# Four modulation quads in other places of a two-layer hybrid step, and sums of squares on GpSimd

### What is the reference?

```python
# per layer l, for the 128 context tokens and the 256 latent tokens
# six vectors of 1024 for each of the two conditions:
sc1, scl1, gc1, sc2, scl2, gc2 = ada_mod(cond, ada_w[l], ada_b[l])   # silu(cond) @ w + b, w: 1024 x 6144
x = x + gc1 * mixer_l(rmsnorm(x, norm_mix[l]) * (1 + scl1) + sc1)
x = x + gc2 * hier_moe(rmsnorm(x, norm_ffn[l]) * (1 + scl2) + sc2)   # 16 experts, top 2
# mixer 0: windowed attention and gated linear attention; mixer 1: RWKV-7, both directions
# rmsnorm(x) = x / sqrt(mean(x*x) + eps) * w
```

### Which lines change?

Quads 8 and 9 leave the end of the first mixer for router 0, where 10 and 11 were. Quad 10's first tile is multiplied at the end of the first expert block, its other three at the start of the recurrent layer, and its turn comes after the LoRA products there. Quad 11 goes into router 1. Two tiles without content enter the front of the stream and are released with the use of the next tile; the ring's positions stay aligned by them. The sum of squares: GpSimd adds chunks 0 to 6 and two products remain (that of the sum and that of chunk 7). The copy of the conditions at the start of the output block goes. The first products of the recurrent layer wait for each weight tile when it is first read, no longer for all four at the start.

```diff
-FRONT = ("q0", "q1", "q2", "AQ1", "AQ23", "q3", "q4a", ..., "q7", "GG2", "q8", "q9")
-LATE_QUADS = (10, 11)
+FRONT = ("q0", "q1", "q2", "AQ1", "AQ23", "none", "none2", "q3", "q4a", ..., "q7", "GG2")
...
+AT_LATE = {8: AT_OUT + N_OUT, 9: AT_OUT + N_OUT + QUAD}
+AT_MOE0 = AT_OUT + N_OUT + 2 * QUAD
+AT_LATE[10] = AT_MOE0 + N_MOE
+AT_RKV = AT_LATE[10] + QUAD
...
+AT_LATE[11] = AT_WO + 4
+AT_MOE1 = AT_LATE[11] + QUAD
...
         def first_rows(pe, at, rhs, ready, chunk_ready):
-            for j in range(4):
-                tile_in(pe, at + j)
             for k in range(KC):
                 pe.wait_ge(chunk_ready, k + 1)
                 for m in range(8):
+                    if k == 0 and m % 2 == 0:
+                        tile_in(pe, at + m // 2)
+                    if k == 0 and m == 7:
+                        pe.wait_ge(s_row, 11)
...
-        LATE_BANKS = {10: (5, 7), 11: (1, 1)}
+        LATE_BANKS = {8: (5, 7), 9: (1, 1), 10: (7, 5), 11: (5, 7)}
...
                     if u == 4:
-                        quad(3, (0, 1), used=1)
+                        quad(3, (0, 1), used=3)
...
                 gates(3)
-                quad(8, (0, 1), used=1)
                 step(3)
-                quad(8, (2, 3))
-                ada_pe_turn(pe, 8)
-                quad(9)
-                ada_pe_turn(pe, 9)
...
         def mixed_out_pool(pool):
-            pool.tensor_copy(SC_L..., SC...).then_inc(s_late, 1)
-            pool.wait_ge(s_late, 1)
+            pass
...
             def route_pe(pe):
                 if l == 0:
-                    pe.wait_ge(s_late, 1)
-                    late_tile(pe, 10, 0)
+                    late_tile(pe, 8, 0)
+                else:
+                    late_tile(pe, 11, 0)
                 pe.wait_ge(s_oqs, 1)
                 pe.matmul(bank(7), ones, SQS, start=True, stop=False)
                 pe.wait_ge(s_oq, KC)
                 pe.matmul(bank(7), ones, SQ[:, KC - 1, :], start=False, stop=True).then_inc(s_nss, 1)
-                if l == 0:
-                    for j in range(1, QUAD):
-                        late_tile(pe, 10, j)
+                for j in range(1, QUAD):
+                    late_tile(pe, (8, 11)[l], j)
...
                 def square_sums_pe(pe):
-                    for m in range(KC):
-                        pe.wait_ge(s_sq, norm * KC + m + 1)
-                        mm = pe.matmul(bank(0), ones, SQ[:, m, :], start=m == 0, stop=m == KC - 1)
-                    mm.then_inc(s_ss, 1)
+                    if l == 0:
+                        pe.wait_ge(s_fa, 6)
+                        late_tile(pe, 10, 0)
+                    pe.wait_ge(s_tq, KC - 2)
+                    pe.matmul(bank(0), ones, SQS, start=True, stop=False)
+                    pe.wait_ge(s_sq, norm * KC + KC)
+                    pe.matmul(bank(0), ones, SQ[:, KC - 1, :], start=False, stop=True).then_inc(s_ss, 1)
+
+                def squares_pool(pool):
+                    for m in range(1, KC - 1):
+                        pool.wait_ge(s_sq, norm * KC + m + 1)
+                        if m >= 2:
+                            pool.wait_ge(s_tq, m - 1)
+                        pool.tensor_tensor(SQS, SQ[:, 0, :] if m == 1 else SQS, SQ[:, m, :], ALU.add).then_inc(s_tq, 1)
...
             # recurrent layer, first block, TensorE
+                for j in range(1, QUAD):
+                    late_tile(pe, 10, j)
                 first_rows(pe, AT_RKV, XM[0], s_pj, s_xk)
```

More of the change, by code:

```diff
@@ L59 @@
 N_MOE = NE * 6
-FRONT = ("q0", "q1", "q2", "AQ1", "AQ23", "q3", "q4a", "GG", "q4b", "q5", "GV", "GV2", "q6", "q7", "GG2", "q8", "q9")
-LATE_QUADS = (10, 11)
+FRONT = ("q0", "q1", "q2", "AQ1", "AQ23", "none", "none2", "q3", "q4a", "GG", "q4b", "q5", "GV", "GV2", "q6", "q7", "GG2")
 def front_tiles():
@@ L79 @@
 AT_AQ1, AT_AQ23, AT_GV, AT_GG, AT_GG2 = (FRONT_AT[name] for name in ("AQ1", "AQ23", "GV", "GG", "GG2"))
-AT_LATE = AT_OUT + N_OUT
-AT_MOE0 = AT_LATE + QUAD * len(LATE_QUADS)
-AT_RKV = AT_MOE0 + N_MOE
+AT_LATE = {8: AT_OUT + N_OUT, 9: AT_OUT + N_OUT + QUAD}
+AT_MOE0 = AT_OUT + N_OUT + 2 * QUAD
+AT_LATE[10] = AT_MOE0 + N_MOE
+AT_RKV = AT_LATE[10] + QUAD
 AT_LORA = AT_RKV + 8
@@ L85 @@
 AT_WO = AT_RKV + 14
-AT_MOE1 = AT_WO + 4
+AT_LATE[11] = AT_WO + 4
+AT_MOE1 = AT_LATE[11] + QUAD
 N_TILES = AT_MOE1 + N_MOE
@@ L329, in first_rows @@
                                    start=k == 0, stop=k == KC - 1)
+                    if k == m == 0:
+                        mm.then_inc(w_used, 1)
                     if k == KC - 1:
@@ L417, in ada_dve, with late_rows_of @@
                                                op0=ALU.add, op1=ALU.mult))
-        SC_L, ROWS_L = area(27509, KC * 32, k=KC, c=32), area(27509 + KC * 32, 512, b=2, n=256)
-        s_late = sem("late_cond_copied")
-        LATE_BANKS = {10: (5, 7), 11: (1, 1)}
+        ROWS_L, ROWS_T = area(29500, 512, b=2, n=256), area(24320, 256)
+        LATE_BANKS = {8: (5, 7), 9: (1, 1), 10: (7, 5), 11: (5, 7)}
+        def late_rows_of(q):
+            return ROWS_T if q == 10 else ROWS_L[:, q % 2, :]
         def late_tile(pe, q, j):
@@ L430, in late_tile @@
                 for g in range(QUAD):
-                    mm = pe.matmul(bank(b, 256)[32 * g:32 * g + 32], SC_L[:, k, :], w[:, a, g, :],
+                    mm = pe.matmul(bank(b, 256)[32 * g:32 * g + 32], SC[:, k, :], w[:, a, g, :],
                                    start=k == 0, stop=k == KC - 1)
@@ L437, in late_rows @@
             act.wait_ge(s_ada, q + 1)
-            act.activation(ROWS_L[:, q % 2, :], bank(LATE_BANKS[q][0], 256), ACT.Copy).then_inc(s_row, 1)
+            act.activation(late_rows_of(q), bank(LATE_BANKS[q][0], 256), ACT.Copy).then_inc(s_row, 1)
         def late_turn(pe, q):
@@ L443, in late_turn @@
             pe.wait_ge(s_row, q + 1)
-            pe.transpose(bank(b, P, 256), ROWS_L[:, q % 2, 0:P], ident).then_inc(w_used, 1)
-            pe.transpose(bank(b, P, 256 + P), ROWS_L[:, q % 2, P:2 * P], ident).then_inc(s_turn, 1)
+            rows = late_rows_of(q)
+            mm = pe.transpose(bank(b, P, 256), rows[:, 0:P], ident)
+            if q != 10:
+                mm.then_inc(w_used, 1)
+            pe.transpose(bank(b, P, 256 + P), rows[:, P:2 * P], ident).then_inc(s_turn, 1)
         def late_dve(dve, q):
@@ L561, in _ @@
                         sp.dma_start(ZVG[h, g, r, 0:2], zgla[r][h]).then_inc(s_zin, 16)
-                stream(sp, AT_OUT + RING)
+                stream(sp, AT_OUT + RING - 1)
                 sp.wait_ge(s_zin, 64)
@@ L971, in _ @@
                         ada_dve(dve, 6 + s)
-                for q in (8, 9):
-                    ada_dve(dve, q)
             @block.scalar
@@ L1149, in _ @@
                 outs(3)
-                for q in (8, 9):
-                    ada_act(act, q)
                 act.wait_ge(s_kv_out, 32)
@@ L1228, in products @@
                                    start=k == 4, stop=k == 3)
+                    if m == 0 and k == 4:
+                        mm.then_inc(w_used, 1)
                 return mm
@@ L1280, in mixed_out_pool @@
         def mixed_out_pool(pool):
-            pool.tensor_copy(SC_L.rearrange("p k c -> p (k c)"), SC.rearrange("p k c -> p (k c)")).then_inc(s_late, 1)
-            pool.wait_ge(s_late, 1)
+            pass
         SQ, SQS, RSD = area(14443, KC * T, k=KC, t=T), area(0, T), area(T, T)
@@ L1376, in moe_block @@
             (s_rw, s_lg, s_m, s_ex, s_mk, s_rk, s_gu, s_silu, s_hid, s_dn, s_acc, s_ord, s_nss, s_nrs, s_nxn, s_nma, s_nmd,
-             s_lt, s_ltt, s_ht, s_hr, s_sl, s_sct, s_cnt, s_pf, s_tp, s_tf, s_wr) = router_sems = tuple(lent(tag + n) for n in (
+             s_lt, s_ltt, s_ht, s_hr, s_sl, s_sct, s_cnt, s_pf, s_tp, s_tf, s_wr, s_tq) = router_sems = tuple(lent(tag + n) for n in (
                 "router_weights_in", "logits_ready", "router_max_ready", "router_exps_ready", "assignment_ready",
@@ L1382, in moe_block @@
                 "slots_ready", "token_rows_sorted", "largest_count_ready", "first_selections_ready",
-                "first_tokens_ready", "first_tokens_stored", "router_factors_in"))
+                "first_tokens_ready", "first_tokens_stored", "router_factors_in", "tail_squares_added"))
             BY_DVE = (2, 4, 6)
@@ L1465, in route_pe @@
                 rows_of(0)
-                if l == 0:
-                    pe.wait_ge(s_nrs, 1)
-                    late_turn(pe, 10)
+                pe.wait_ge(s_nrs, 1)
+                late_turn(pe, (8, 11)[l])
                 pe.wait_ge(s_lt, 1)
@@ L1477, in route_pe @@
                     for j in range(QUAD - 1):
-                        late_tile(pe, 11, j)
+                        late_tile(pe, 9, j)
                 pe.wait_ge(s_rw, 32)
@@ L1485, in route_pe @@
                 if l == 0:
-                    late_tile(pe, 11, QUAD - 1)
+                    late_tile(pe, 9, QUAD - 1)
                 pe.wait_ge(s_hr, 3)
@@ L1495, in route_pe @@
                     if l == 0 and k == 3:
```

(35 more changed lines are left out.)

### What does the profiler show before the change?

How to read it: one execution, slowest core, us unless ns; L and a number is a source line. 1 busy time by engine, 2 the same in 40 slices (tenths; PEclk the granted TensorE clock), 3 DMA queues, 4 the chain that set the end, 5 groups by cost and what they waited for, 6 DMA issues and landing times. The chain is left out here.

```text
span 1517.6 us, 41452 instructions
## 1 busy us (share of the span) xinstructions
PE 1405.3 (93%) x17824; PEld 895.8 (59%) x17824; DVE 555.1 (37%) x1405; ACT 515.1 (34%) x1162; POOL 319.8 (21%) x349
## 2 busy tenths in 40 slices
PE   6999989989999999899988888898888899999997
PEld 3655655555555555455567777777754655555553
DVE  2153222621121114712136666667624411111126
ACT  3354321321121111311356766776422221121112
POOL 0055200100000001100155777766310200000010
PEclk9999999999999999999999999999999999999999
DMA  9736574899999999032100000000033699999991
GB/s 393 287 132 254 197 308 159 315 376 393 372 378 369 377 379 389 29 118 104 56 4 6 6 6 5 6 5 6 6 142 129 256 348 376 370 378 372 374 389 65
DMA packets 54326, 327.53 MB, mean 216 GB/s; under 512 B 6711, under 2 KB 10295, under 8 KB 19257
## 3 DMA queue, kind: packets, MB, share of 16 engines
q1 hardware_dynamic: 44720, 292.67, 49.9%
q0 software_dynamic: 5248, 19.01, 3.2%
q10 hardware_dynamic: 4232, 14.04, 2.4%
HBM read 303.53 MB, written 22.16 MB: 215 GB/s over the span
## 5 line engine op out<-in xcount | busy, mean ns | idle before, releaser
L1681 PE MATMUL ps<-ring,arena 128*64 128x256 f32 x2048 | 243.8, 386 | 6.3 <-ACT arena L1796 5.2
L1681 PEld LDWEIGHTS ps<-ring,arena 128*64 128x64 f32 x2048 | 142.3, 138 | 97.0 <-issue 36.3
L1691 PE MATMUL ps<-ring,arena 128*32 128x128 f32 x4096 | 131.9, 275 | 0.0
L1885 DVE TENSOR_TENSOR arena<-arena,ps 64x256 f32<-64x256 f32 (+1 forms) x128 | 40.6, 358 | 249.1 <-ACT arena L1802 249.1
L1717 PE MATMUL ps<-ring,arena 128*64 128x512 f32 x512 | 129.8, 605 | 0.0
L1801 ACT ACTIVATE arena<-ps 64x256 f32<-64x256 f32 x64 | 24.1, 377 | 308.7 <-PE ps L1681 308.7
L1691 PEld LDWEIGHTS ps<-ring,arena 128*32 128x32 f32 x4096 | 106.1, 110 | 26.5 <-issue 25.2
L1935 POOL DMA_INDIRECT arena<-moe_rows,arena x12 | 11.4, 953 | 522.2 <-DMA moe_rows<-arena 519.1
L1809 ACT ACTIVATE arena<-ps 32x256 f32<-32x256 f32 x128 | 47.8, 374 | 160.4 <-PE ps L1717 159.3
L1900 DVE COPY arena<-ps 64x512 f32<-64x512 f32 x64 | 44.0, 688 | 109.0 <-PE ps L1717 108.3
L1723 PE MATMUL ps<-ring,arena 128*32 128x256 f32 x1024 | 71.3, 388 | 0.0
(11 more groups left out here) (369 smaller groups left out, 2445.7 us busy)
## 6 DMA issues: line engine op xcount, KB each, us to landing
ring<-wstream SPq DMA_DIRECT2D x268, 1024.0 KB, 7.7
moe_rows<-arena ACTq DMA_DIRECT2D x28, 384.0 KB, 6.8
arena<-moe_tokens POOLq DMA_DIRECT2D x12, 512.0 KB, 6.2
arena<-wfirst SPq DMA_DIRECT2D x3, 1024.0 KB, 17.3
moe_rows<-arena ACTq DMA_DIRECT2D x4, 512.0 KB
XT<-xT SPq DMA_DIRECT2D x2, 768.0 KB, 5.2
consts<-cst SPq DMA_DIRECT2D x1, 1488.0 KB, 23.5
yT<-HT SPq DMA_DIRECT2D x3, 384.0 KB, 3.2
```

What stands on the lines that cost most here:

```text
L1681: mm = pe.matmul(bank(h, 256)[HD * x:HD * x + HD], TOKE[:, k, 0:MANY], w[:, kk, x, :], start=k == 0, stop=k == KC - 1)
L1691: mm = pe.matmul(bank(2 + h, P)[FEW * x:FEW * x + FEW], TOKE[:, k, MANY:CAP], w[:, kk, x // 2, x % 2 * P:x % 2 * P + P], start=k == 0, sto ...
L1885: hid = dve.tensor_tensor(x, x, bank(b, GU - 256 if b > 1 else 256)[HD:P], ALU.mult)
```

### How fast was the old version?

| | before |
|---|---|
| median of 3 runs | 1526.4 us (1525.79 to 1526.54) |
| profiled execution, its own time | 1519.41 us |
| profiled execution, span | 1517.6 us |
| granted TensorE clock, mean | 0.983 |
| TensorE busy | 1405.3 us, 93% |
| VectorE / ScalarE / GpSimd busy | 37% / 34% / 21% |
| DMA moved | 327.53 MB, mean 216 GB/s |

### What was expected?

TensorE, busy 93% of the span, was taken as the bound where work taken off it runs last. Savings of 10.9 + 2.6 + 1 + 1.5 - 1 = 15 us gave 1511.4 us, range 1506.5 to 1516.5.

### Faster or slower?

Run time went down by 0.94%.

The kernel took 1511.3 us (median of 4 runs, 1510.55 to 1512.9) against 1526.1 us before (4 runs, 1524.56 to 1526.54): ratio 0.9906, 95% interval 0.9889 to 0.9923, or 12 to 17 us less. In two later sessions the kernel before scattered from 1518.69 to 1530.9 us (25 runs), so single spans of the profile must be compared stage by stage. The kernel after was timed in the first session only. An experiment's distance from it is therefore given twice: between the medians, and between the ratios to the kernel before of the same session.

The account below looks back on a forecast made before the run.

Parts of the forecast that it names:

- the end of the first mixer: Last scan step to output product: without the quads the output product starts near 213.7, about 10.9 us saved.
- The strongest way to slower: Weight ring starves at quad 3, fourth recurrent tile and router 1; weight stream bounds first mixer's end: 1531 us; slower 0.02.
- The end of the first expert block: Layer 0's expert tail: GpSimd adds the squares, two products remain, and the end comes about 2.6 us sooner.
- the end of the second expert block: Layer 1's expert tail: squares come every 0.9 us, so GpSimd lags; about 1 us saved.
- The recurrent start: Start of the recurrent layer: three tiles of quad 10, 2.8 us, fill TensorE's 5.62 us gap; 2 us back.
- The turn of the quad moved here: Recurrent layer: the turn of quad 10 costs 0.5 us, taken off the 2 us expected back there.
- Router 1: First tile delays the sum by 1.07 us, but logits waited 3.00 us for their weights anyway; counted as zero.
- The ring shortened by two empty tiles: First mixer: quad 3's last tile is issued near 103.6, wanted at 108.5, landing takes 4.7 to 7.7; about 1 us lost.

### Why was the prediction right in the total, and where its parts were off?

It forecast 1511.4 us, and the kernel took 1511.3. The agreement to a tenth is luck: single executions of the kernel before scatter over 12 us, and of the six terms of the sum some were too small and some too large, one by 1.2 to 1.8 us.

**The main cause is the end of the first mixer, where two quads of modulation products no longer stand between the last scan step and the output product.** The prediction said that the quads stood there one behind the other, with ScalarE's copies, the turns and waits for their weight tiles, and that 10.9 us would go: 1.9 us of half a quad ahead of the step, the rest behind it. The stretch from the value products to the output product fell from 76.8 us (77.4 in a second trace) to 65.6: 11.3 to 11.8 us. (In two experiments that left this stretch as the change has it, it took 65.9 and 67.4 us. In the second of these the first 32 passes of the value products ran at a granted clock of 0.62 and took 5.36 us instead of 3.67.)

With the whole chain of two quads put back into the changed kernel, without any wait for tiles, the stretch took 74.0 us and the kernel 1519.3 us, so about 8 us are the chain itself. Of the other 2.8 to 3.3 us, waits for the last quad's tiles account for 2.1 to 2.2 (0.68 and 1.42 us in the first trace before, 0.76 and 1.42 in the second); they were not removed alone, and about 1 us stays open. With TensorE's products alone put back, 7.1 us of them, the output product came only 4.8 us later, as 2.3 us ran beside ScalarE's last eviction, store and table load; 1.7 us came back by a clock that stayed up, which leaves 3.1. The whole chain costs 8 us where the products alone cost 3.1. TensorE waits for the copies and additions between the quads (0.50, 0.27 and 0.50 us), and the chain ends in a copy by ScalarE, whose store and table load then run behind the products and not beside them: 2.6 us from the last quad product to the next block, against 0.33 with the products alone. The clock did not stay up behind it either: 0.58 from 225 to 229 us, against 1.00 at the same place with the products alone (221 to 225).

**The strongest way to slower, a ring that starves and a mixer's end bound by its weight stream, did not occur.** The DMA share of 1.01 before (213 to 217 us) came with loads for tiles that the quads used and for later stages, which is read from the order of the stream and was not tested. With the quads gone the share is 0.00 just before the block that needs the output weights (209 to 213 us), and no output tile is waited for. At the fourth recurrent tile a weight load waited 0.48 us in the kernel after, while TensorE's products ran on; in router 1 no tile was waited for.

**The end of the first expert block**, forecast 2.6 us sooner by letting GpSimd add the squares, gave 2.6 to 2.9: 23.55 and 23.20 us became 20.65, and 20.60 with GpSimd's sums as the only change.

**The step that failed is the end of the second expert block, forecast 1 us sooner.** It came 0.2 to 0.8 us later: 15.76 and 15.77 us became 15.94, and 16.09 to 16.56 in other kernels with the change. The prediction took the cost of one of GpSimd's additions, 1.0 us, but not the time from one to the next: six take 6.70 us with their semaphores, 1.1 us each, against a square every 0.89 us. Nor did it count what the idle time does: TensorE stands idle for 3.04 us, and its two products then take 2.47 us at a granted clock of 0.63, where the same two take 1.56 us at the end of the first expert block. The Trainium skill, GPSIMD Engine Reference, "3.1 Elementwise — side-by-side cycle accounting", measures a two-input addition at about half of VectorE's speed on a larger tile. The trace agrees in kind: 997 ns on GpSimd against 550 ns for VectorE's addition of the same 128 x 384 squares in the output block.

**The recurrent start**, forecast 2 us sooner because three tiles of a quad fill TensorE's idle time and keep the clock up, gave 2.1 to 2.3: the first 64 products took 43.78 and 43.60 us before and 41.51 after (41.44 to 41.98 in three other kernels with the filler). With all four tiles moved ahead of the gap they took 43.42 us and the clock fell to 0.50. With GpSimd's sums alone, and the gap as it was, they took 42.99 in one trace, which leaves some 0.7 us unexplained. The prediction read a clock of 0.55 over the first 17 passes; the windows of the kernel before show 0.50 from 626 to 630 us and a mean of 0.67 from 626 to 634, so the clock rose again within those passes. TensorE: Matmul & The Clock Gate, in the Trainium skill, under "What's actually happening", has the clock at two levels only, 1.2 and 2.4 GHz, set by TensorE's recent activity. The granted clocks of 0.50 and 1.00 fit these two, and we read values between them as windows that span a change. The turn of the quad moved here (the transposition of its rows), forecast 0.5 us, costs 0.22 us of TensorE.

**Router 1**, forecast at zero, is near zero for another reason. The prediction took the 3.00 us wait for the router weights' DMA as the one that hides the first tile of the quad moved there. It doesn't hide it: from the sum to the logits 4.5 us pass in every trace, with or without the quad, and in a second trace of the kernel before the same wait is put down to ScalarE's modulated chunk (2.93 us). The tile delays the sum by its 1.07 us (the rest of the recurrent layer, with the turn above, grew from 491.3 and 491.8 us to 492.2 to 493.7 in the five kernels with the quad). But the other three tiles fill the wait behind the sum, and the logits take 6.05 us instead of 7.03, as the granted clock is 1.00 and not 0.64 (1160 to 1164 us after, 1166 to 1170 before).

**The ring shortened by two empty tiles** was forecast to cost 1 us at the last tile of the fourth quad (quad 3). It cost 1.4 us, one quad later, at the second tile of quad 4; with the empty tiles moved behind the mixer's last weights the wait was gone, and the stretch from the attention to the value products took 67.1 us against 68.9.

By the parts whose change is understood, with the two traces of before averaged: -11.6 (mixer's end), -2.7 (first expert tail), -2.2 (first recurrent products), +1.4 (tile of quad 4), +1.3 (tile of quad 11, turn), -0.9 (rest of router 1), +0.2 to 0.8 (second expert tail). That is -14.2 or so, against -14.8 measured with 2.6 us either way. The stages outside this sum scatter by more than it misses. What varies most, the first expert block (303.35 to 309.46 us over eight traces), was not explained; nothing here shows that the change moves it, nor could eight traces exclude a microsecond.

### What carries over to other kernels?

Here side work was best put where its engine waits for another in any case, and out of the last stretch before a block ends: ask which engine's last instruction releases the block, and put nothing more on that engine there. TensorE's busy time would have misled: it fell by 7.4 us between the two traces, while the medians fell by 14.8. Filler in a gap of TensorE can pay twice, by its own work and by the clock of what follows, but on the wrong side of the gap the same three tiles cost 3.7 us. Handing a sum to a slower engine pays only where its terms arrive more slowly than that engine adds: 1.3 us apart in layer 0 it gained 2.6 to 2.9 us, 0.89 us apart in layer 1 it lost 0.2 to 0.8.

### What did the runs show of the hardware that was not expected?

Useless work cost less than its own time, by overlap and by the granted clock: of 7.11 us of products put behind the last step of the first mixer, 2.3 ran beside ScalarE's work and 1.7 came back, since 16 passes of the output product that take 7.09 us in the kernel after took 5.40 at a granted clock of 1.00 behind them. They cost 3.1 us by the stages, and 1.1 to 2.0 by the times.

The start of the program is not the same twice. The same 32 passes took 10.56 us in the first trace before and 12.25 us after, at a granted clock of 1.00 and of 0.59 from 22 to 26 us, though no product ahead of them differs between the kernels; the second trace before had 0.57 there and is 3.4 us longer up to the attention as well. The Trainium skill, TensorE: Matmul & The Clock Gate, "What's actually happening", calls the number of slow products at the start "run-variable". These traces agree.

The releaser that a trace names for a wait on several semaphores can be the wrong one of two that ended close together: in router 1 a wait of 3.00 us was put down to a DMA in one trace and one of 2.93 us to ScalarE in another of the same kernel, and when the sum ahead of it came 1.07 us later, the logits came later by as much.
